# A mixture-of-experts kernel: a tenth buffer for expert weights, and first listed loads without loop counts

## The diff under test

`rbuf` (2192 columns) and `cbm` (1536) give way to one buffer `xbuf` of 4096 columns. It serves as `cbm` at first and then as a fourth gate buffer, for item 3, which is now a fixed expert (expert 2). That gate matrix is loaded in quarters beside four of the ring's blocks during the `g` units. The routing's work arrays move into columns of `work` and `bias_raw`, and their constants are set at unit BR0 + 12 in place of BR0; the expert intermediates move from `cbm` into `zu`. From item 4 on, the gate buffers and the up buffers rotate out of step by one. The loads of items 3 to 6 are written out; the first waits for the list alone, `items_ready` 1. The loop counts are computed later on VectorE, behind the routing weights, and the second pair of items is written out on each engine ahead of its loop. The load of the final norm's weights moves behind the loads of item 6, from `zu` into `xbuf`.

```diff
-        rbuf = sb("rbuf", [P, 2192])
-        cbm = sb("cbm", [P, 4, 384])
+        xbuf = sb("xbuf", [P, 4096])
+        cbm = xbuf[:, 0:1536].rearrange("p (a b) -> p a b", a=4)
...
-        wg_s = [chunks(b, KC) for b in (hbuf[:, :], gbuf[:, :], slot[2])]
+        wg_s = [chunks(b, KC) for b in (hbuf[:, :], gbuf[:, :], slot[2], xbuf[:, :])]
...
         def held(g, q, j):
-            n = 2 * q + j + 2
-            return n % 3, 2 * g + n // 3
+            n = 2 * q + j + 4
+            return (n - 1) % 3, 2 * g + (n - 1) // 3, n % 3, 2 * g + n // 3
...
                 ahead = n - UNITS[BR0][1] - RING
+                if ahead in (-8, -7, -6, -5):
+                    sp.wait_ge(ssd_w, 16)
+                    quarter(wg_s[3], w_gate, 2, ahead + 8, g_in[3])
...
-            sp.wait_ge(x1_part, 4)
-            sp.dma_start(fw, final_norm_w...).then_inc(fw_in, 16)
-            sp.wait_ge(items_ready, 2)
-            threes = sp.value_load(loops[0:1, 3:4], min_val=0, max_val=P // 3 - 2)
-            rest = sp.value_load(loops[0:1, 4:5], min_val=0, max_val=2)
...
             def load_item(i, j):
-                e = sp.value_load(eint[0:1, bass.ds(3 * i + (j + 3), 1)], min_val=0, max_val=NE - 1)
-                sp.wait_ge(gu_done, 3 * i + (j + 1))
...
-                sp.wait_ge(down_done, 3 * i + (j + 1))
...
+                e, b = expert_of(3 * i + (j + 7)), (j + 1) % 3
+                sp.wait_ge(gu_done, 3 * i + (j + 5))
+                load_gate(e, j)
+                load_up(e, b)
+                sp.wait_ge(down_done, 3 * i + (j + 5))
+                load_down(e, b)
+
+            sp.wait_ge(items_ready, 1)
+            early = [expert_of(4)]
+            sp.wait_ge(gu_done, 1)
+            whole_load(wu_s[0], w_up, 2, u_in[0])
+            load_gate(early[0], 0)
+            sp.wait_ge(down_done, 1)
+            whole_load(wd_s[0], w_down, 2, dn_in[0])
+            for j in (1, 2):
+                early.append(expert_of(4 + j))
+                sp.wait_ge(gu_done, j + 1)
+                load_up(early[j - 1], j)
+                load_gate(early[j], j)
+                sp.wait_ge(down_done, j + 1)
+                load_down(early[j - 1], j)
+            sp.wait_ge(gu_done, 4)
+            load_up(early[2], 0)
+            sp.wait_ge(down_done, 4)
+            load_down(early[2], 0)
+            sp.dma_start(fw, final_norm_w...).then_inc(fw_in, 16)
+            sp.wait_ge(items_ready, 3)
+            threes = sp.value_load(loops[0:1, 3:4], min_val=0, max_val=P // 3 - 3)
+            rest = sp.value_load(loops[0:1, 4:5], min_val=0, max_val=2)
...
             gather_first(0)
+            start_sums((1,))
             rank(1)
             start_sums((0,))
...
-            start_sums((1, 2))
+            start_sums((2,))
...
+            item(1, 0, (2, 0, 2, 0))
+            item(1, 1, (3, 0, 0, 1))
+            pe.wait_ge(items_ready, 3)
```

More of the change, by code:

```diff
@@ L137, in build_trunk @@
     LAST = {unit[1]: u for u, unit in enumerate(UNITS)}
-    CONSTS = 25
+    CONSTS = 26
     PAR_IN, GATE_IN = 16 * 9, 16 * 11
@@ L169, in build_trunk @@
         select = sb("select", [72, 36], F32R)
-        bias_raw = sb("bias_raw", [38, 512])
+        bias_raw = sb("bias_raw", [P, 512])
         bias_rows = sb("bias_rows", [P, 512], F32R)
@@ L238, in build_trunk @@
         actT = wide[:, 3584:3840].rearrange("p (j i s) -> p j i s", j=2, i=2)
[L239 to L242, removed]
+        u_tail = zu[:, :, :].rearrange("p c t -> p (c t)")
+        combt = u_tail[:, 0:512]
+        gus = u_tail[:, 512:1024].rearrange("p (j n) -> p j n", j=2)
+        ysb = u_tail[:, 1024:1536].rearrange("p (j n) -> p j n", j=2)
         conv_tail = acc[:, :, :].rearrange("p a b -> p (a b)")
@@ L249, in build_trunk @@
         tgt = thb[:, 2, 0:64]
-        u_tail = zu[:, :, :].rearrange("p c t -> p (c t)")
-        fw = u_tail[:, 0:D]
-        last_sq = u_tail[:, D:2 * D]
+        fw = xbuf[:, 0:D]
+        last_sq = xbuf[:, D:2 * D]
         slot = [ring[:, i, :, :, :].rearrange("p h c n -> p (h c n)") for i in range(RING)]
-        wg_s = [chunks(b, KC) for b in (hbuf[:, :], gbuf[:, :], slot[2])]
+        wg_s = [chunks(b, KC) for b in (hbuf[:, :], gbuf[:, :], slot[2], xbuf[:, :])]
         wu_s = [chunks(b, KC) for b in (ybuf[0][:, :], ybuf[2][:, :], slot[0])]
@@ L259, in build_trunk @@
         brow = sb("brow", [P, NR])
-        lg = rbuf[:, 0:144].rearrange("p (t n) -> p t n", t=NT)
+        lg = bias_raw[:, 0:144].rearrange("p (t n) -> p t n", t=NT)
         top = sb("top", [P, NT, 8])
@@ L266, in build_trunk @@
         ohg = sb("ohg", [P, NT, NG])
-        egs = rbuf[:, 144:272].rearrange("p (t e g) -> p t e g", t=NT, e=EG)
+        egs = wide[:, 3712:3840].rearrange("p (t e g) -> p t e g", t=NT, e=EG)
         ein = sb("ein", [P, NT, EG])
@@ L270, in build_trunk @@
         eid = sb("eid", [P, NT, 2])
-        ohe = rbuf[:, 272:528].rearrange("p (a e) -> p a e", e=NE)
-        ohm = rbuf[:, 528:656].rearrange("p (a e) -> p a e", e=NE)
-        rke = rbuf[:, 656:912].rearrange("p (a e) -> p a e", e=NE)
+        ohe = wide[:, 3072:3328].rearrange("p (a e) -> p a e", e=NE)
+        ohm = wide[:, 3584:3712].rearrange("p (a e) -> p a e", e=NE)
+        rke = wide[:, 3328:3584].rearrange("p (a e) -> p a e", e=NE)
         rank = sb("rank", [P, NT * 2])
@@ L280, in build_trunk @@
         pidx = sb("pidx", [P, 1])
-        first_blk = rbuf[:, 912:1424].rearrange("p (e b) -> p e b", b=8)
-        gcst = rbuf[:, 1424:1488]
+        first_blk = wide[:, 2048:2560].rearrange("p (e b) -> p e b", b=8)
+        gcst = bias_raw[:, 144:208]
         place0 = sb("place0", [P, 1])
-        cnt8 = rbuf[:, 1488:2000].rearrange("p (e b) -> p e b", b=8)
-        nbk = rbuf[:, 2000:2192].rearrange("p (a e) -> p a e", e=NE)
+        cnt8 = wide[:, 2560:3072].rearrange("p (e b) -> p e b", b=8)
+        nbk = bias_raw[:, 208:400].rearrange("p (a e) -> p a e", e=NE)
         itc = sb("itc", [P, 8])
@@ L410, in build_trunk @@
         rows_copied = sem("rows_copied")
-        g_in = [sem(f"g_in{j}") for j in range(3)]
+        g_in = [sem(f"g_in{j}") for j in range(4)]
         u_in = [sem(f"u_in{j}") for j in range(3)]
@@ L476, in build_trunk @@
         U_SPLIT = {BR0 + 20: 0, BR0 + 21: 1, OUT0: 2, OUT0 + 1: 3}
-        G_FIRST, U_FIRST, D_FIRST = (64, 64, 16), (64, 16, 16), (64, 16, 16)
+        G_FIRST, U_FIRST, D_FIRST = (64, 64, 16, 64), (64, 16, 16), (64, 16, 16)
         def pair_of(g, q):
-            return 3 * g + (q + 1)
+            return 3 * g + (q + 2)
         def held(g, q, j):
-            n = 2 * q + j + 2
-            return n % 3, 2 * g + n // 3
+            n = 2 * q + j + 4
+            return (n - 1) % 3, 2 * g + (n - 1) // 3, n % 3, 2 * g + n // 3
         block = ctx.enter_context(nc.Block())
@@ L558, in _, with load_gate @@
             whole_load(wd_s[2], w_down, NE - 1, dn_in[2])
-            sp.wait_ge(x1_part, 4)
-            sp.dma_start(fw, final_norm_w.rearrange("(a n) -> a n", a=1).to_broadcast([P, D])).then_inc(fw_in, 16)
-            sp.wait_ge(items_ready, 2)
-            threes = sp.value_load(loops[0:1, 3:4], min_val=0, max_val=P // 3 - 2)
-            rest = sp.value_load(loops[0:1, 4:5], min_val=0, max_val=2)
-            def load_item(i, j):
-                e = sp.value_load(eint[0:1, bass.ds(3 * i + (j + 3), 1)], min_val=0, max_val=NE - 1)
-                sp.wait_ge(gu_done, 3 * i + (j + 1))
+            def load_gate(e, j):
@@ L569, in load_item, with load_up, load_down @@
                 sp.dma_start(wg_s[j], w_gate[0, bass.ds(e, 1), :, :].rearrange(
                     "a (p c) n -> p (a c) n", p=P)).then_inc(g_in[j], 16)
+            def load_up(e, j):
                 sp.dma_start(wu_s[j], w_up[0, bass.ds(e, 1), :, :].rearrange(
                     "a (p c) n -> p (a c) n", p=P)).then_inc(u_in[j], 16)
-                sp.wait_ge(down_done, 3 * i + (j + 1))
+            def load_down(e, j):
                 sp.dma_start(wd_s[j], w_down[0, bass.ds(e, 1), :, :].rearrange(
@@ L575, in load_item, with expert_of @@
                     "a (p c) n -> p (a c) n", p=P)).then_inc(dn_in[j], 16)
+            def expert_of(m):
+                return sp.value_load(eint[0:1, bass.ds(m, 1)], min_val=0, max_val=NE - 1)
+            def load_item(i, j):
+                e, b = expert_of(3 * i + (j + 7)), (j + 1) % 3
[4 more added lines that the diff above has]
+                load_down(e, b)
@@ new lines, in _ @@
+            assert 2 * T // SLOT - 4 >= 4
+            sp.wait_ge(items_ready, 1)
[12 more added lines that the diff above has]
+                load_down(early[j - 1], j)
@@ L577, in _ @@
+            sp.wait_ge(gu_done, 4)
+            load_up(early[2], 0)
+            sp.wait_ge(down_done, 4)
+            load_down(early[2], 0)
+            sp.dma_start(fw, final_norm_w.rearrange("(a n) -> a n", a=1).to_broadcast([P, D])).then_inc(fw_in, 16)
+            sp.wait_ge(items_ready, 3)
```

(73 more changed lines are left out.)

## The computation

```python
h = _rmsnorm(x, norm1_w[layer])
x = x + _hybrid_mixer(h, ...)          # w_in, three mixers, gates, w_branch, w_out
h = _rmsnorm(x, norm2_w[layer])
x = x + _hier_moe(h, ...)
return _rmsnorm(x, final_norm_w)

def expert_block(args):                # _hier_moe: top-1 group, top-2 experts in it
    xb, e = args
    return (jax.nn.silu(xb @ w_gate[e]) * (xb @ w_up[e])) @ w_down[e]
```

## Where the time went without the edit

| what | value |
| --- | --- |
| median of 3 runs | 1405.73 us (1405.45 to 1406.88) |
| the profiled execution: own time, span | 1405.19 us, 1403.4 us |
| TensorE matmul (PE) busy | 1120.9 us, 80% |
| VectorE (DVE) busy | 539.9 us, 38% |
| ScalarE (ACT) busy | 338.9 us, 24% |
| moved by DMA | 471.68 MB, mean 336 GB/s |
| chain that ended last | PE 48%, DMA 45% |

### Its profile

One profiled execution on the slowest core, in us unless ns is written; L12 is line 12 of the kernel. 1 busy time (PEld: TensorE's weight loads), 2 busy tenths in 40 slices (PEclk: granted clock), 3 DMA queues, 4 the chain that ended last, 5 costly groups with the idle time before them and its releaser, 6 DMA issues.

```text
span 1403.4 us, 26564 instructions
## 1 busy us (share of the span) xinstructions
PE 1120.9 (80%) x11193; PEld 805.7 (57%) x11193; DVE 539.9 (38%) x1254; ACT 338.9 (24%) x651; POOL 10.7 (1%) x34
## 2 busy tenths in 40 slices
PE   5999999999999888867767677677775777667764
PEld 5998999888878755544434443344443444434442
DVE  5775767976696641311221112211122111221112
ACT  4654665864634300100000000000000000000001
POOL 3000000000000000000000000000000000000000
PEclk9999999999999989998988888888898788988997
DMA  6555434444488789999999999999999999999995
GB/s 163 177 186 184 132 121 140 152 149 150 150 289 306 282 351 426 426 430 428 429 429 428 429 429 428 430 428 428 430 427 429 430 427 428 430 428 429 429 428 231
DMA packets 90798, 471.68 MB, mean 336 GB/s; under 512 B 12952, under 2 KB 45936, under 8 KB 67068
## 3 DMA queue, kind: packets, MB, share of 16 engines
q1 hardware_dynamic: 87912, 470.53, 83.4%
q10 hardware_dynamic: 2836, 0.45, 0.2%
HBM read 469.91 MB, written 1.05 MB: 336 GB/s over the span
## 4 chain that ended last, share of the span: by engine, by line
PE 48%; DMA 45%; DVE 3%; ACT 2%; issue 1%; SPq 0%; ACTq 0%; DVEq 0%
DMA ybuf<-in_w_up 27%; DMA ring<-in_w_up 17%; PE bank L939 10%; PE acc L712 9%; PE acc L714 8%; PE acc L713 8%; PE bank L916 3%; PE bank L960 2%; PE acc L970 1%; DVE ring_parts L1300 1%; DMA ring<-in_w_out 0%; PE acc L791 0%; SPq L569 0%; PE bank L947 0%; PE acc L873 0%
## 5 line engine op out<-in xcount | busy, mean ns | idle before, releaser
L1716 DVE SCALAR_TENSOR_TENSOR tmpu<-acc,bank 128x128 f32<-128x128 f32 x63 | 18.1, 288 | 646.2 <-ACT acc L1233 646.2
L939 PE MATMUL bank<-ybuf,acc 128*32 128x256 f32 x1344 | 198.1, 457 | 0.0
L1300 DVE TENSOR_TENSOR ring_parts<-ring,ring_parts 128x1024 fp32r<-128x1024 f32 x136 | 160.4, 1221 | 60.8 <-ACT ring_parts L1073 60.7
L712 PE MATMUL acc<-hbuf_parts,ring_parts 128*128 128x256 f32 x512 | 148.8, 291 | 5.4 <-DVE hbuf_parts L1317 5.4
L1073 ACT ACTIVATE ring_parts<-ring 128x1024 fp32r<-128x1024 f32 x136 | 135.9, 1049 | 54.4 <-DMA ring<-in_w_branch 31.0
L713 PE MATMUL acc<-hbuf_parts,ring_parts 128*128 128x256 f32 x512 | 145.9, 285 | 0.0
L714 PE MATMUL acc<-hbuf_parts,ring_parts 128*128 128x256 f32 x512 | 145.8, 285 | 0.0
L1231 ACT ACTIVATE cbm<-bank 128x256 f32<-128x256 f32 x63 | 24.1, 383 | 500.0 <-PE bank L939 500.0
L939 PE MATMUL bank<-hbuf,acc 128*32 128x256 f32 x672 | 100.3, 460 | 45.3 <-DMA ybuf<-in_w_up 45.3
L939 PE MATMUL bank<-ring,acc 128*32 128x256 f32 x1344 | 97.8, 451 | 46.7 <-DMA ring<-in_w_up 45.0
L939 PE MATMUL bank<-gbuf,acc 128*32 128x256 f32 x672 | 97.8, 452 | 45.0 <-DMA ybuf<-in_w_up 45.0
(11 more groups left out here) (360 smaller groups left out, 1571.9 us busy)
## 6 DMA issues: line engine op xcount, KB each, us to landing
ybuf<-in_w_up SPq DMA_DIRECT2D x41, 2048.0 KB, 37.8
ring<-in_w_in SPq DMA_DIRECT2D x52, 1024.0 KB, 5.2
ring<-in_w_gate SPq DMA_DIRECT2D x21, 2048.0 KB, 33.5
ring<-in_w_up SPq DMA_DIRECT2D x21, 2048.0 KB, 38.0
mbuf<-in_w_down SPq DMA_DIRECT2D x21, 2048.0 KB, 35.7
ring<-in_w_down SPq DMA_DIRECT2D x21, 2048.0 KB, 36.4
hbuf<-in_w_gate SPq DMA_DIRECT2D x20, 2048.0 KB, 33.4
ybuf<-in_w_down SPq DMA_DIRECT2D x20, 2048.0 KB, 36.0
```

Of the source, the lines that this page charges most:

```text
L712: pe.matmul(to, ah, bh, start=start, stop=False)
L939: mm = pe.matmul(GUB[32 * g:32 * g + 32, T * j:T * j + T], xg[:, c, 32 * j:32 * j + 32], w, start=(c == 0), stop=(c == KC - 1))
L1300: dve.tensor_tensor(ring_parts[:, n % RING, 0, c, :], ring[:, n % RING, 0, c, :], ring_parts[:, n % RING, 1, c, :].bitcast(F32), ALU.subtr ...
L1716: dve.scalar_tensor_tensor(gt1[:, j, :, :], tht[:, j, :, :], 1.0, tr[:, :, 0:64], ALU.add, ALU.mult)\
```

## On the chip

Slower: a run takes 0.7% more time than it did.

| what | before | after |
| --- | --- | --- |
| median | 1406.31 us, 4 runs (1405.45 to 1406.99) | 1415.53 us, 4 runs (1415.01 to 1417.33) |
| the profiled execution: own time, span | 1405.19 us, 1403.4 us | 1415.01 us, 1413.2 us |
| moved by DMA | 471.68 MB | 478.11 MB |

The change makes the kernel slower: ratio of after to before 1.007, 95% interval 1.0057 to 1.0082, 9.2 us by the medians. The forecast was 1401.1 us, faster.

What follows compares the result with a forecast made beforehand. The prediction took weight transfers at 428 GB/s to bound the kernel from about 502 to 1385 us. Its terms, -4.9 + 1.2 - 0.9 = -4.6 us, gave 1401.1 us, in a range of 1399.0 to 1403.6 us.

Steps and rivals of the forecast that it cites:

- three terms: Item stage and its start: early gate matrix -4.9 us, later final norm's weights +1.2, first listed load without loop counts -0.9.
- the forecast's own sum: Whole kernel: -4.9 + 1.2 - 0.9 = -4.6 us, so 1401.1 us.
- What bounds the stage: From about 502 to 1385 us: weight transfers bound the kernel, 428 GB/s with DMA engines full from 680 to 1380 us.
- the thinner first rounds: First rounds of items: the queue does not run dry, as PE needs about 11 us per item, the queue 14.7.
- The first term: Fourth item's gate matrix, 2.10 MB, moves out of the transfer-bound stretch into the g blocks: 4.9 us less.
- The forecast's way to the slower side: At the ring's blocks: four quarter loads make PE wait about 2 us each, 8 us in all, 1409 us; slower: 0.05.
- The second term: Final norm's weights, loaded before the saturated stretch, now stand in it: 0.52 MB at 428 GB/s, 1.2 us more.
- The third term: After the first gate and up product: without loop counts before the first listed load's issue, some 0.9 us comes back.

## Review

### Why the prediction was wrong

**The main cause.** The changed kernel is slower because it works on one item more, an expert that no token has chosen. The change turns expert 2 from an expert of the list, which is entered only if it has tokens, into a fixed one, and in this input expert 2 has none. The records of TensorE's combining matmuls (those that add an item's rows to the output) went from 1008 to 1024, 16 to an item, and the weight queue from 470.53 to 476.82 MB, three matrices of 2.10 MB. The item stage is bound by transfers at 428 GB/s, so 6.29 MB cost 14.7 us. Two runs show it from both sides. With expert 3, which has tokens, in place of expert 2, and nothing else of the change undone, the kernel took 1398.15 us in place of 1415.53, against 1405.10 of the kernel before on the same chip; in the traces 15.3 us of that went between the issue of the first load that waits for the first product of gate and up weights (below: the first listed load) and the last landing. With expert 2 fixed in the kernel before in place of expert 1, it took 1420.27 us, 15.2 more.

**The step that failed** is the one that reduced the change to three terms, an early gate matrix, a later load of the final norm's weights and a first listed load without loop counts: the sum took the fourth item as one of the same 63, and so missed a fourth term of +14.7 us. With it the forecast's own sum is -4.6 + 14.7 = +10.1 us; 9.2 was measured. The page before gave the sign: 63 items for 64 experts means that at least one expert has no tokens. To know which, the routing had to be worked out from the reference's inputs.

**What bounds the stage** was said rightly: 428 GB/s from 680 to 1380 us in both traces. The Trainium skill's page "DMA: Bandwidth & Descriptors", section Measured, has 425 GB/s for 16 MB loaded by one core alone, issued from GpSimd. The trace is near that, with 428 for 2 MB loads issued by SyncE. Nor did the thinner first rounds run the queue dry, as forecast: from 508 to 1370 us it was 428 GB/s before and after.

**The first term**, 4.9 us less for a gate matrix loaded early where the DMA engines had room, held. With the matrix loaded late again (and expert 3 as the fixed item) the kernel took 1405.00 us, 6.9 more than with it early; from the first listed load to the last landing of the chain it was 5.3 us more. The forecast's way to the slower side, quarter loads that hold up the ring so that PE waits, did not occur: in the changed kernel they were issued from 332 to 353 us, and PE was busy for all of the 70 us from 310 to 380 us.

**The second term**, 1.2 us more for the final norm's weights, was not measured by itself. The first listed load to the last landing took 880.40 us before and 879.39 with expert 3, 1.0 less, where 4.9 - 1.2 = 3.7 less was forecast. Of the 2.7 us between them, some 1.2 are in what the last landing marks: at it 1.29 MB of the final weights were still to come before (242 GB/s for 5.35 us), and only 0.79 MB with expert 3 (143 GB/s for 5.50 us). Another 0.5 us fits the rate in the last 40 us ahead of it, 428 GB/s before and 423 with expert 3; the other traces show 422 to 423 with the change and 427 without. Why, and the remaining 1.0 us, stays open.

**The third term**, the first listed load without the loop counts, was forecast at 0.9 us and measured at 1.1: the lag from the end of the product to the issue went from 1.09 us to nothing. No run put the counts back alone; in the kernel before with expert 2 as a fixed item the lag was 1.8 us. The load moved by more, from 501.25 to 498.68 us in the changed kernel and to 497.11 with expert 3, because the product itself took less: 5.9 us in the kernel before, from 494.3 to 500.16, with TensorE's clock granted at 0.50 (1.2 GHz) until 498 us; 4.7 us in the changed kernel; and 3.9 with expert 3, where the clock was at 1.00 (2.4 GHz). This is the row of the kernel before (the third last number is the clock):

```profile
494.00:498.00 4.00, 4.00 (x38) 1.82 (x41) 3.30 (x15) 0.00 (x0) 0.00 (x0) 0.50 0.67 282
```

The product also began earlier, by 0.3 us in the changed kernel and by 1.1 with expert 3. A likely source of a part of it was not in the forecast: the routing constants are set 12 units later, and PE no longer waits for VectorE among the first `br` units (those of w_branch). In the kernel before it waited there for 1.2 us, until 400.19. Of that kernel, 380 to 400 us:

```profile
380.00:400.00 20.00, 18.91 (x83) 15.10 (x81) 18.82 (x31) 10.32 (x15) 0.00 (x0) 1.00 0.72 252
```

and of the changed kernel:

```profile
380.00:400.00 20.00, 20.00 (x90) 16.38 (x89) 18.24 (x23) 11.27 (x15) 0.00 (x0) 1.00 0.68 244
```

PE's busy time goes from 18.91 to 20.00 us of 20. No run moved the constants alone, so that they are the cause is not shown.

**All but the extra item**: with expert 3 the gain is 7.0 us by the medians, 4.2 to 8.9 by the interval of the ratio (0.9937 to 0.997), which holds the forecast 4.6. That this number comes out near is in part luck. In the traces the span is 8.4 us shorter, and only 1.0 of it is in the transfers, where the forecast had 3.7. Another 4.1 lie before the first listed load: 1.1 are the lag that was forecast, 2.0 the shorter product and 1.1 its earlier start. The last 3.3 lie behind the last landing, where the forecast had nothing: 1.9 are the last product, 5.75 us mostly at half clock before and 3.88 us at full clock, and 1.4 the output's stores, which took 4.0 us to land before and 2.7 in every other trace, that of the kernel before with expert 2 as a fixed item too, so this is not the change. The trace with expert 3 is also of one of the two faster of its four runs (1396.61 and 1396.86 us, against 1399.44 and 1399.99).

### What to carry to other kernels

Before work that depends on the data is made fixed so that its operands can be loaded early, look up in the data whether it would have been done at all: in a stage bound by transfers an item without data costs its transfers in full, here 15.2 us measured for 6.29 MB (the kernel before with one such item), against the 5.3 us of transfers that the early matrix saved. Compare the bytes and instruction counts of both pages first; 6.29 MB and 16 matmul records too many pointed to one item more before any experiment. And choose the fixed items by which are surely or most likely needed.

### What the runs showed of the hardware

TensorE's granted clock differed where the matmuls hardly did. From 488 to 496 us it was 1.00 with expert 3 as the fixed item, 0.50 with that item's gate matrix loaded late, and 0.50 and then 0.58 with the sums of bank 1 later. The first gate and up product took 3.9 us at the full clock, against 5.9 us in the kernel before, mostly at the half. The last product of the kernel showed the same, 3.88 us against 5.75. These are single traces, one of each kernel, and what set the clock in each was not found.

One core held 428 GB/s of weight loads from 508 to 1370 us, in matrices of 2 MB that SyncE issued; the mean busy share of its 16 DMA engines was 1.01.
